# Where a mixture-of-experts item weights its output rows: a gated modulation row made ahead, or products from PSUM behind the down projection

## The diff under test

VectorE no longer makes the gated modulation rows of an item ahead of the down product. In layer 0 each half of each block is now made from PSUM: the product with gate 0 and modulation row 0 goes to item_y, the product with gate 1 and modulation row 1 to a spare part of `rows`, and an addition in SBUF joins them. VectorE signals s_yr when all additions of the half are done. The waits for the earlier store and for the item's own gates move behind the wait for the first half's down product. Layer 1 keeps its one operation for each half and block.

```diff
--- before.py
+++ after.py
@@ -1616,6 +1616,7 @@
             with ExitStack() as c:
                 idx = sb(c, "item_tokens", [P, 1], I32)
                 own = sb(c, "item_gate", [P, 2, 1])
+                part = rows[:, 3, :].rearrange("p (n d) -> p n d", n=2)
                 xT = sb(c, "item_xT", [P, KD, CM])
                 aT = sb(c, "item_aT", [P, FB, CM])
                 sg = sb(c, "item_silu", [P, 2, CM])
@@ -1787,31 +1788,21 @@
                             nc.vector.tensor_copy(xT[:, r * m:(r + 1) * m, 0:room(j)],
                                                   xtb(r)[:, 0:m * 256 if m > 1 else room(j)].rearrange("p (k c) -> p k c", k=m)[:, :, 0:room(j)]).then_inc(s_xT, 1)
 
-                    def gates(j, b, n, r):
-                        if isinstance(j, int):
-                            return gate[0:r, n, first_block(j) + b:first_block(j) + b + 1]
-                        return own[0:r, n, :]
-
-                    def mixed_rows(j):
-
-                        for b, (r0, r1) in enumerate(blocks(j)):
-                            r = r1 - r0
-                            nc.vector.tensor_scalar(yr[0:r, b, :], rows[0:r, 0, :], gates(j, b, 0, r), None, ALU.mult).then_inc(s_part, 1)
-                            dve.wait_ge(s_part, halves(j) + 2 * b + 1)
-                            nc.vector.scalar_tensor_tensor(out=yr[0:r, b, :], in0=rows[0:r, 1, :], scalar=gates(j, b, 1, r), in1=yr[0:r, b, :],
-                                                           op0=ALU.mult, op1=ALU.add).then_inc(s_part, 1)
-
-                    def gated(j, h, b, r0, r1):
-
-                        r = r1 - r0
-                        src = bank(4 + h if by_rows(j) else rowb[b])[0:r, :]
+                    def gated(j, h, b, r0, r1, gates):
+
+                        src = bank(4 + h if by_rows(j) else rowb[b])[0:r1 - r0, :]
                         cols = slice(h * HALF, (h + 1) * HALF)
-                        dst = yr[0:r, b, cols]
-                        if l:
-                            return nc.vector.scalar_tensor_tensor(out=dst, in0=src, scalar=gates(j, b, 0, r), in1=rows[0:r, 0, cols],
-                                                                  op0=ALU.mult, op1=ALU.mult)
-                        dve.wait_ge(s_part, halves(j) + 2 * b + 2)
-                        return nc.vector.tensor_tensor(dst, src, dst, ALU.mult)
+                        dst = yr[0:r1 - r0, b, cols]
+                        m = nc.vector.scalar_tensor_tensor(out=dst, in0=src, scalar=gates(0), in1=rows[0:r1 - r0, 0, cols], op0=ALU.mult, op1=ALU.mult)
+                        if l == 0:
+                            n = h * len(blocks(j)) + b
+                            extra = part[0:r1 - r0, n % 2, :]
+                            m.then_inc(s_part, 1)
+                            nc.vector.scalar_tensor_tensor(out=extra, in0=src, scalar=gates(1), in1=rows[0:r1 - r0, 1, cols],
+                                                           op0=ALU.mult, op1=ALU.mult).then_inc(s_part, 1)
+                            dve.wait_ge(s_part, (halves(j) + n) * 3 + 2)
+                            m = nc.vector.tensor_tensor(dst, dst, extra, ALU.add).then_inc(s_part, 1)
+                        return m
 
                     def item(j):
                         C = room(j)
@@ -1821,21 +1812,27 @@
                             dve.wait_ge(s_sg, j * 8 + b + 1)
                             nc.vector.tensor_tensor(aT[:, b, 0:C], sg[:, b % 2, 0:C], gub(j, b, 1), ALU.mult).then_inc(s_a, 1)
                         take_x(j + 1)
-                        if not isinstance(j, int):
-                            dve.wait_ge(s_own, j - (FIXED - 1))
-                        if not isinstance(j, int) or j:
-
-                            dve.wait_ge(s_st, moved(j))
-                        if l == 0:
-                            mixed_rows(j)
                         for h in range(2):
                             if by_rows(j):
                                 dve.wait_ge(s_y, j * 8 + 4 * h + 12)
                             else:
                                 dve.wait_ge(s_yt, yrows(j) + h + 1)
+                            if h == 0 and (not isinstance(j, int) or j):
+
+                                dve.wait_ge(s_st, moved(j))
+                            if not isinstance(j, int) and h == 0:
+                                dve.wait_ge(s_own, j - (FIXED - 1))
                             for b, (r0, r1) in enumerate(blocks(j)):
-                                m = gated(j, h, b, r0, r1)
-                            m.then_inc(s_yr, 1)
+                                if isinstance(j, int):
+                                    gates = lambda n: gate[0:r1 - r0, n, first_block(j) + b:first_block(j) + b + 1]
+                                else:
+                                    gates = lambda n: own[0:r1 - r0, n, :]
+                                m = gated(j, h, b, r0, r1, gates)
+                            if l:
+                                m.then_inc(s_yr, 1)
+                            else:
+                                dve.wait_ge(s_part, (halves(j) + (h + 1) * len(blocks(j))) * 3)
+                                dve.sem_inc(s_yr, 1)
 
                     take_x(0)
                     for j in range(FIXED):
```

## The program it belongs to

```python
def grouped_moe(h, router_w, router_b, w_gate, w_up, w_down):
    ...
    gate = jnp.take_along_axis(scores, expert, axis=-1)
    gate = gate / jnp.sum(gate, axis=-1, keepdims=True)
    flat_e = expert.reshape(-1)
    order = jnp.argsort(flat_e)
    tok = order // TOP_K
    sizes = jnp.bincount(flat_e, length=N_EXPERTS).astype(jnp.int32)
    xs = h[tok]
    a = lax.ragged_dot(xs, w_gate, sizes)
    u = lax.ragged_dot(xs, w_up, sizes)
    y = lax.ragged_dot(jax.nn.silu(a) * u, w_down, sizes)
    y = y * gate.reshape(-1)[order][:, None].astype(y.dtype)
    return jnp.zeros_like(h).at[tok].add(y.astype(h.dtype))

def reference(x, c, ctx, c_ctx, ...):
    ...
    for i in range(DEPTH):      # DEPTH = 2
        ...
        if last:
            y = grouped_moe(hl.reshape(-1, d_model), ...)
            xl = xl + mod_l[5] * y.reshape(b, s, d_model)
        else:
            ...
            tokens = jnp.concatenate([hl.reshape(-1, d_model), hc.reshape(-1, d_model)], axis=0)
            y = grouped_moe(tokens, ...)
            xl = xl + mod_l[5] * y[:n_lat].reshape(b, s, d_model)
            xc = xc + mod_c[5] * y[n_lat:].reshape(xc.shape)
    return rms_norm(xl, final_norm)
```

## The kernel as it stood

| | before |
|---|---|
| median of 3 runs | 4147.3 us (4146.22 to 4154.01) |
| profiled execution: its own time, its span | 4147.3 us, 4145.4 us |
| TensorE matmul busy (PE) | 3827.7 us, 92% |
| TensorE weight load busy (PEld) | 2943.1 us, 71% |
| VectorE busy (DVE) | 1238.5 us, 30% |
| ScalarE busy (ACT) | 765.0 us, 18% |
| GpSimd busy (POOL) | 405.3 us, 10% |
| mean granted TensorE clock | 0.954 |
| expert stage of layer 0, first and last write of item_y | 1104.0 to 2047.1 us |

### One profiled run, no edit

The page is one execution under the profiler, slowest core; times in us unless marked ns, Lnnn a source line. Parts: engine busy times, 40 slices in busy tenths (PEclk is TensorE's granted clock), DMA queues, the critical chain, the costliest instruction groups (busy, mean ns, idle before and its releaser), DMA issues. The chain is left out here.

```text
span 4145.4 us, 54748 instructions
## 1 busy us (share of the span) xinstructions
PE 3827.7 (92%) x22892; PEld 2943.1 (71%) x22892; DVE 1238.5 (30%) x3160; ACT 765.0 (18%) x1684; POOL 405.3 (10%) x396
## 2 busy tenths in 40 slices
PE   6999999897899999999779999999795999999994
PEld 3666766644767999998546666666544899997873
DVE  3333333414211111211255555555514111111113
ACT  2223333401000000000023333333300000000001
POOL 3000000033000000000131111111032000000002
PEclk8999999997899999999879999999896999999997
DMA  5469200113644567789530000000104655679995
GB/s 159 166 222 340 103 25 20 52 42 116 207 132 141 184 211 248 265 268 312 194 102 11 16 16 16 16 16 6 46 31 163 199 170 198 209 259 307 315 308 181
DMA packets 448425, 621.04 MB, mean 150 GB/s; under 512 B 25720, under 2 KB 343544, under 8 KB 441920
## 3 DMA queue, kind: packets, MB, share of 16 engines
q1 hardware_dynamic: 420360, 514.31, 37.7%
q0 software_dynamic: 20080, 75.70, 5.0%
q10 hardware_dynamic: 7752, 27.59, 1.8%
HBM read 548.07 MB, written 69.87 MB: 149 GB/s over the span
## 5 line engine op out<-in xcount | busy, mean ns | idle before, releaser
L1710 PE MATMUL ps<-item_xT,expert_ring 128*128 128x128 f32 (+9 forms) x8192 | 1169.7, 306 | 1.1 <-DVE item_xT L1787 1.1
L1710 PEld LDWEIGHTS ps<-item_xT,expert_ring 128*128 128x128 f32 x8192 | 1115.8, 192 | 57.2 <-issue 5.7
L1743 PE MATMUL ps<-item_aT,expert_ring 128*128 128x144 f32 (+8 forms) x2304 | 409.9, 334 | 0.0
L1822 DVE TENSOR_TENSOR item_aT<-item_silu,ps 128x128 f32<-128x128 f32 (+9 forms) x256 | 83.7, 327 | 1068.0 <-ACT item_silu L1764 1068.0
L1743 PEld LDWEIGHTS ps<-item_aT,expert_ring 128*128 128x128 f32 x2304 | 361.8, 194 | 23.9
L1764 ACT ACTIVATE item_silu<-ps 128x128 f32<-128x128 f32 (+9 forms) x256 | 79.1, 309 | 1297.9 <-PE ps L1710 1297.9
L366 PE MATMUL ps<-hT,oT 128*128 128x512 f32 x576 | 254.4, 602 | 1.4 <-PEq L972 0.7
L722 PE MATMUL ps<-hT,w_group 128*128 128x512 f32 (+1 forms) x704 | 254.7, 515 | 0.4 <-PEq L289 0.4
L1064 PE MATMUL ps<-hT,w_group 128*128 128x512 f32 (+1 forms) x576 | 232.6, 547 | 0.5 <-PEq L289 0.5
L1660 POOL DMA_INDIRECT gathered<-h_rows,slot_tokens x49 | 50.7, 1034 | 1639.9 <-PE ps L1693 1634.1
L366 PEld LDWEIGHTS ps<-hT,oT 128*128 128x128 f32 x576 | 110.2, 193 | 136.6 <-issue 136.6
(11 more groups left out here) (232 smaller groups left out, 3833.7 us busy)
## 6 DMA issues: line engine op xcount, KB each, us to landing
expert_ring<-in_expert_w_gate SPq DMA_DIRECT2D x128, 1024.0 KB, 5.3
expert_ring<-in_expert_w_up SPq DMA_DIRECT2D x128, 1024.0 KB, 8.1
expert_ring<-in_expert_w_down SPq DMA_DIRECT2D x64, 2048.0 KB, 9.8
oT<-in_mod_w SPq DMA_DIRECT2D x40, 1024.0 KB, 6.4
slot_out<-rows POOLq DMA_DIRECT2D x8, 4096.0 KB, 43.7
w_group<-in_w_qkv SPq DMA_DIRECT2D x48, 512.0 KB, 3.8
slot_out<-item_y ACTq DMA_DIRECT2D x35, 512.0 KB, 7.5
h_rows<-hr SPq DMA_DIRECT2D x18, 512.0 KB, 2.6
```

Of the source, the lines that this page charges most:

```text
L1710: m = nc.tensor.matmul(gub(j, b, w), ring[:, b // 2, k, w * 256 + (b % 2) * P:w * 256 + (b % 2 + 1) * P], xT[:, k, 0:C], start=k == 0, sto ...
L1743: m = nc.tensor.matmul(yb(j, d), ring[:, 4 + d // 4, f, (d % 4) * P:(d % 4 + 1) * P], aT[:, f, 0:C], start=f == 0, stop=f == FB - 1)
L1822: nc.vector.tensor_tensor(aT[:, b, 0:C], sg[:, b % 2, 0:C], gub(j, b, 1), ALU.mult).then_inc(s_a, 1)
```

## Timing with the edit

The edit cost 0.90% of the run time.

| | before | after |
|---|---|---|
| median | 4148.4 us (4146.2 to 4154.0, 4 runs) | 4185.8 us (4184.2 to 4187.5, 4 runs) |
| profiled execution: its own time, its span | 4147.3 us, 4145.4 us | 4180.0 us, 4178.1 us |
| TensorE matmul busy | 3827.7 us | 3835.6 us |
| VectorE busy | 1238.5 us | 1264.5 us |
| mean granted TensorE clock | 0.954 | 0.952; 0.950 to 0.952 in the other executions |

The ratio after to before is 1.0090, 95% interval 1.0077 to 1.0102: the change made the kernel 37.5 us slower. The forecast was 24.5 us.

A forecast was written before the change was run, and what follows sets the result against it. The prediction took TensorE to bound the changed stage; 23 us of stalls at the fifth transpose and 1.4 us at the last item's end came to +24.5 us on 4147.3. It forecast 4171.5 us, range 4162 to 4180.

The forecast's parts named there:

- TensorE bounds the stage: Layer 0's experts: TensorE busy for 219 of 220 us at granted clock 0.98, VectorE for 42 us.
- taking the early products away gives nothing: Early products of gates and modulation, larger one 1.28 us a block: removing them frees nothing that TensorE waits for.
- about 2.1 us of VectorE's time behind the down product: Layer 0, per half and block: two operations from PSUM at 0.75 us and an addition; 2 x 2.14, some 4.2 with overlap.
- The addition: Addition in SBUF per half and block in layer 0: estimated at 0.64 us, half of the 1024-wide one's 1.28.
- The fifth transpose: Layer 0's eleven items above 128 slots: transpose back waits until half 0 is read; stalls of 1.2 to 2.4, 23 us together.
- The second halves and the items of 128 slots hide theirs: Second half lies under the next item's first group; items of 128 slots use two banks; no stall from either.
- the last item ends 1.4 us later: End of the last item: 1.4 us later, added to the stalls.
- a wait costs its own length: Eleven items' stalls entered the sum at their lengths, 23 us, with a granted clock of 0.98 in the stage.
- the forecast sum: Whole kernel: +24.5 us on 4147.3, from 23 us of stalls and 1.4 us at the last item's end.
- The range, up to 4180 us: Whole kernel's time: 4162 to 4180 us around 4171.5; chance of slower 0.90, within 0.2% 0.07, faster 0.03.

## Afterwards

### Why the prediction fell short

The measured loss is 37.5 us (4148.4 to 4185.8 us), and its main cause is one late signal: in layer 0's eleven items of more than 128 slots TensorE waits for VectorE to finish the first half of the output rows. It waits for 23.7 us in all, and on top of that its clock falls to the lower level (1.2 instead of 2.4 GHz) behind a part of these waits; the first costs about 24 us, the second 12 to 13. With a schedule that gives VectorE two groups of down matmuls instead of one, and the change's arithmetic kept, the kernel took 4150.1 us against 4150.2 before (ratio 1.0003, 0.9994 to 1.0013).

- **TensorE bounds the stage, and taking the early products away gives nothing.** Right. With these products kept and only the signal of the first half made late, the kernel was as slow as after the change (4187.1 us); with the products gone and no long wait it was as fast as before (4150.1).
- **Each half and block has about 2.1 us of VectorE's time behind the down product, about 4.2 us for two blocks.** Right: 4.16 us in the first item. The addition took 0.69 us against an estimate of 0.64.
- **The fifth transpose, the first into a PSUM bank that VectorE must have read, is held; 2.3 us at 144 slots, 2.2 at 160, 1.6 at 208, 1.2 at 240, 2.4 and 2.3 with three blocks (304 and 320 slots); 23 us in all.** Right: 2.44, 2.22, 1.60, 1.18, 2.36 and 2.14, together 23.7. The 0.14 us at 144 slots come from the 2.3 us that were taken for a group there, an average that holds slow groups too; at the upper clock one takes 2.13. The second halves and the items of 128 slots hide theirs, and the last item ends 1.4 us later, as forecast.
- **The step that failed: a wait costs its own length.** The sum took the granted clock of the kernel before, 0.98 in a stretch of the stage, as given for the kernel after as well. It had no term for what idle time does to it. In the profiled execution five of the eleven groups of matmuls behind a wait ran slow, for example 4.01 us instead of 2.34 behind a wait of 2.22 us, at a granted clock of 0.57. The time lost to the lower clock, summed over the stage as the part of the granted clock below 1, rose from 6.8 to 15.4 us. With TensorE kept busy through the same waits by matmuls whose product is not used, it was 5.1 us and the kernel took 4174.1 us against 4149.7, that is 24.4 us (17.8 to 32 by the interval of the ratio). This is the forecast sum, closer than the runs can tell; the other 12 to 13 us of the loss come with the idle time, and in the traces the clock accounts for 10.2 of them, 8.5 of these behind the waits. The rest is seen only in executions without a trace. The Trainium skill, TensorE: Matmul & The Clock Gate, section "HAM oscillation — how this bites in real kernels", tells of this mechanism for waits on transfers: the next burst of matmuls starts at the lower clock. This trace agrees in kind for five of eleven waits (0.57 behind the first), with waits on VectorE of 2.22 to 2.44 us, which are shorter than the waits of the page's example.
- **The range, up to 4180 us, was too narrow at the top** for the same reason: all that it allowed for was the length of the waits.

The trace of the kernel before held a warning. Even there the granted clock was 0.62 in the stretch 1700 to 1704, right behind transposes before which TensorE's timeline shows no wait at all. A stage whose clock falls without a wait gave reason to allow for more falls behind waits of 2 us.

What stays open is why one wait brings a fall and an equal one doesn't (groups of 144 slots took 3.64 and 2.13 us behind waits of 2.44 us each), and so how much a single execution loses. With the waits at 23.7 us again and the first seven transposes of an item one group of matmuls later, the kernel's runs lay between 4173.3 and 4190.0 us. Nor does any run show what brings the falls at the start of a down projection.

### What to carry to other kernels

When work moves from ahead of a matmul product to behind it, find the next TensorE instruction that reuses the PSUM bank and count what TensorE has to do until then: here one group of 2.3 us against 4.2 us of VectorE's work made the loss, and two groups took all of it away. Price a TensorE wait of about 2 us in a dense stage above its length: here eleven waits of 23.7 us, with 1.4 us at the end of the last item, cost 37.5 us. A run with the wait filled by matmuls of no use separates the two parts.

### What the hardware showed beyond the forecast

The clock fell to its lower level behind single waits of 1.93 to 2.44 us with TensorE busy on both sides, in five of eleven items in each of three kernels that have such waits (one traced execution each), and behind none where the waits were filled. Behind waits of 0.88 to 1.60 us no group was slow (two in each kernel), nor behind the one of 1.79. A fall cost up to 1.7 us for a group of sixteen instructions. Falls were also seen with no such wait at all, at the start of down projections in the kernel before (four times in its layer-0 stage).
